# Indexer scores: two of eight heads summed by GpSimd from SBUF, six by VectorE

### Which function is being tuned?

```python
def mix_proj(x, g_pre, w_in, ln_g, ln_b):
    B, T = x.shape[0], x.shape[1]
    h = rms_norm(x, g_pre)
    p = h @ w_in
    q, k, v, iq, ik, iw, zu, zv = jnp.split(p, _split_points(), axis=-1)
    q = q.reshape(B, T, N_HEADS, HEAD_DIM)
    k = k.reshape(B, T, N_HEADS, HEAD_DIM)
    v = v.reshape(B, T, N_HEADS, HEAD_DIM)
    iq = iq.reshape(B, T, N_IDX_HEADS, IDX_DIM)
    iw = iw * (N_IDX_HEADS ** -0.5)
    u = jax.nn.gelu(zu)
    vg = layer_norm(jax.nn.gelu(zv), ln_g, ln_b).reshape(B, T, GMLP_GROUPS, GMLP_GROUP_DIM)
    return q, k, v, iq, ik, iw, u, vg

def dsa_attend(q, iq, iw, lim, k, v, ik, topk):
    """Indexer top-k selection then attention over gathered keys.
    q (B,T,H,D), iq (B,T,HI,DI), iw (B,T,HI), lim (T,) number of admissible keys per query,
    k/v (B,S,H,D), ik (B,S,DI)."""
    S = k.shape[1]
    idx_logits = jnp.einsum('bthe,bse->bths', iq.astype(jnp.float32), ik.astype(jnp.float32)) * (IDX_DIM ** -0.5)
    score = jnp.einsum('bth,bths->bts', iw.astype(jnp.float32), jax.nn.relu(idx_logits))
    admissible = jnp.arange(S, dtype=jnp.int32)[None, :] < lim[:, None]
    score = jnp.where(admissible[None], score, -jnp.inf)
    top_score, top_idx = lax.top_k(score, topk)
    valid = top_score > -jnp.inf
    gather = jax.vmap(lambda a, i: a[i])
    k_sel = gather(k, top_idx)
    v_sel = gather(v, top_idx)
    logits = jnp.einsum('bthd,btkhd->bthk', q.astype(jnp.float32), k_sel.astype(jnp.float32)) * (HEAD_DIM ** -0.5)
    logits = jnp.where(valid[:, :, None, :], logits, -jnp.inf)
    probs = jax.nn.softmax(logits, axis=-1)
    out = jnp.einsum('bthk,btkhd->bthd', probs, v_sel.astype(jnp.float32))
    return out.astype(q.dtype)

def mem_kv(mem, g_mem, w_mk, w_mv):
    B = mem.shape[0]
    m = rms_norm(mem, g_mem)
    mk = (m @ w_mk).reshape(B, N_MEM, MEM_HEADS, MEM_HEAD_DIM)
    mv = (m @ w_mv).reshape(B, N_MEM, MEM_HEADS, MEM_HEAD_DIM)
    return mk, mv
```

### Which lines change?

GpSimd now sums heads 0 and 1 of each tile. For these units ScalarE writes the relu to one of two SBUF buffers, not back to PSUM; GpSimd multiplies each by its head's weight and adds them into the tile's scores, and VectorE adds heads 2 to 7 after that. The two GpSimd units of a tile stand between later heads of the tile before it. TensorE reuses the banks of a GpSimd unit as soon as the relu is done. The second half of the memory value product moves from units 16 to 27 to units 26 to 37; the weights for it are split at other places (two before the units, two after the units 6 and 8). After units 48 to 51 TensorE makes one of the three column blocks of the first query projection, which project_select did before; the loads and splits of those weights are placed around GpSimd's sums.

```diff
--- before.py
+++ after.py
@@ -392,6 +392,7 @@
 
     nc, ps, sem = c.nc, c.ps, functools.partial(passing_sem, c)
     iq = c.iq_at.put("i_iq", [P, HEADS, T], F32R)
+    keys_at = m.at
     ikr = m.put("i_ikr", [IKW, KEYS])
     ikh = m.put("i_ikh", [P, KEYS], F32R)
     ikl = m.put("i_ikl", [P, KEYS], F32R)
@@ -399,18 +400,31 @@
     iws = m.put("i_iws", [P, NT, HEADS])
     cik = m.put("i_cik", [P, 2, HD])
     mkv = m.put("i_mkv", [P, 2, 512])
+    POOL_HEADS, BEGUN = 2, 3
+    rl = [Memory(nc, keys_at).put("i_rl0", [P, SEQ]), m.put("i_rl1", [P, SEQ])]
     cache_in, iq_hi, iq_lo, ikr_done = (sem("i_" + n) for n in ("cache_in", "iq_hi", "iq_lo", "ikr_done"))
     ctr_done, keys_hi, keys_lo, itr_done, ikn_done, iws_done = (sem("i_" + n) for n in ("ctr_done", "keys_hi", "keys_lo", "itr_done", "ikn_done", "iws_done"))
     mkv_mm, mkv_done, qk_done, relu_done, score_done, stores = (sem("i_" + n) for n in ("mkv_mm", "mkv_done", "qk_done", "relu_done", "score_done", "stores"))
     mkv_out = [sem(f"i_mkv_out{i}") for i in range(2)]
+    begun = sem("i_begun")
 
     tiles = by_features(c.w_in[0], C_IQ) + [c.w_in[0].rearrange("(k p) n -> p k n", p=P)[:, :, C_IK:C_IK + IKW]] + by_rows(c.w_mk[0]) + by_rows(c.w_mv[0])
     widths = [W] * 4 + [KD * IKW] + [W] * 8
     NW = len(tiles)
-    units = [(i, h) for i in SEL for h in range(HEADS)]
+    units = [(SEL[0], h) for h in range(POOL_HEADS)]
+    for i, then in zip(SEL, SEL[1:] + [None]):
+        for h in range(POOL_HEADS, HEADS):
+            units.append((i, h))
+            if then is not None and 0 <= h - POOL_HEADS - 2 < POOL_HEADS:
+                units.append((then, h - POOL_HEADS - 2))
+
+    def summed(u):
+
+        return sum(h >= POOL_HEADS for _, h in units[:u + 1])
 
     MKV = 3 * KD
-    mkv_at = (4, 4 + MKV // 2)
+    mkv_at = (4, 26)
+    QUERY_AT = 48
 
     def queries(r, j, hh):
 
@@ -432,19 +446,45 @@
                 o = (c.o_mkp, c.o_mvp)[u // 2][0, 0].rearrange("m h d -> m (h d)")
                 sync.wait_ge(mkv_done, u + 1)
                 sync.dma_start(o[(u % 2) * P:(u % 2 + 1) * P, :], mkv[:, u % 2, :]).then_inc(mkv_out[u % 2], 16)
-            for n, tile in enumerate(by_features(c.w_in[0], C_Q)):
-                c.w.load(sync, NW + n, tile)
+                if u == 2:
+                    for n in range(2):
+                        c.w.load(sync, NW + n, by_features(c.w_in[0], C_Q)[n])
+            for n in range(2, 4):
+                c.w.load(sync, NW + n, by_features(c.w_in[0], C_Q)[n])
             sync.wait_ge(stores, 32)
             for i in range(2):
                 sync.wait_ge(mkv_out[i], 32)
 
         @block.gpsimd
         def _(pool):
-            for n in range(AHEAD, NW):
+            def begin(k):
+
+                i = SEL[k]
+                r = rows_of(i)
+                sc = c.mask[0:r, MOFF[i]:MOFF[i] + LIM[i]]
+                pool.wait_ge(relu_done, units.index((i, 0)) + 1)
+                pool.tensor_scalar(sc, rl[0][0:r, 0:LIM[i]], iws[0:r, i, 0:1], None, ALU.mult).then_inc(begun, 1)
+                second = rl[1][0:r, 0:LIM[i]]
+                pool.wait_ge(relu_done, units.index((i, 1)) + 1)
+                pool.tensor_scalar(second, second, iws[0:r, i, 1:2], None, ALU.mult).then_inc(begun, 1)
+                pool.wait_ge(begun, BEGUN * k + 2)
+                pool.tensor_tensor(sc, sc, second, ALU.add).then_inc(begun, 1)
+
+            for n in range(AHEAD, NW - 2):
                 c.w.split_lo(pool, n, n % 4, width=widths[n])
-
+            pool.wait_ge(iws_done, 2)
+            begin(0)
+            c.w.split_lo(pool, NW - 2, (NW - 2) % 4, width=widths[NW - 2])
+            begin(1)
+            c.w.split_lo(pool, NW - 1, (NW - 1) % 4, width=widths[NW - 1])
+            for k in range(2, 5):
+                begin(k)
             c.w.wait_used(pool, NW)
-            for n in range(AHEAD):
+            c.w.split_both(pool, NW, 0)
+            begin(5)
+            c.w.split_both(pool, NW + 1, 1)
+            begin(6)
+            for n in range(2, AHEAD):
                 c.w.split_both(pool, NW + n, n)
 
         @block.scalar
@@ -473,6 +513,8 @@
             act.wait_ge(ikr_done, 4)
             for r in range(2):
                 act.activation(ikh[64 * r:64 * r + 64, :], ikr[0:HD, :], ACT.Copy).then_inc(keys_hi, 1)
+            split(9)
+            split(10)
             act.wait_ge(itr_done, 1)
             act.activation(ikn[:, 0:4, :], ps[:, 3, 0:4 * IKW].rearrange("p (t e) -> p t e", e=IKW), ACT.Copy).then_inc(ikn_done, 1)
             act.activation(ikn[:, 4:8, :], ps[:, 4, 0:4 * IKW].rearrange("p (t e) -> p t e", e=IKW), ACT.Copy).then_inc(ikn_done, 1)
@@ -494,10 +536,16 @@
                 act.wait_ge(qk_done, u + 1)
                 b = 1 + 2 * (u % 3)
                 s_ = ps[0:r, b:b + n, 0:LIM[i] // n]
-                act.activation(s_, s_, ACT.Relu).then_inc(relu_done, 1)
-
-                if u in (0, 2, 4, 6):
-                    split(9 + u // 2)
+                out = s_
+                if h < POOL_HEADS:
+                    k = SEL.index(i)
+                    if k:
+                        act.wait_ge(begun, BEGUN * (k - 1) + (1, 3)[h])
+                    out = rl[h][0:r, 0:LIM[i]].rearrange("p (b n) -> p b n", b=n)
+                act.activation(out, s_, ACT.Relu).then_inc(relu_done, 1)
+
+                if u in (6, 8):
+                    split(8 + u // 2)
                 for v in range(2):
                     if u == mkv_at[v] + MKV // 2 + 1:
                         mkv_leave(2 + v)
@@ -523,13 +571,15 @@
                 n = len(halves(LIM[i]))
                 sc = c.mask[0:r, MOFF[i]:MOFF[i] + LIM[i]].rearrange("p (b n) -> p b n", b=n)
                 relu = ps[0:r, 1 + 2 * (u % 3):1 + 2 * (u % 3) + n, 0:LIM[i] // n]
+                if h < POOL_HEADS:
+                    continue
                 dve.wait_ge(relu_done, u + 1)
-                if h == 0:
-                    dve.tensor_scalar(sc, relu, iws[0:r, i, 0:1], 0.0, ALU.mult, ALU.add).then_inc(score_done, 1)
+                if h == POOL_HEADS:
+                    dve.wait_ge(begun, BEGUN * (SEL.index(i) + 1))
                 else:
-                    dve.wait_ge(score_done, u)
-                    dve.scalar_tensor_tensor(out=sc, in0=relu, scalar=iws[0:r, i, h:h + 1],
-                                             in1=sc, op0=ALU.mult, op1=ALU.add).then_inc(score_done, 1)
+                    dve.wait_ge(score_done, summed(u) - 1)
+                dve.scalar_tensor_tensor(out=sc, in0=relu, scalar=iws[0:r, i, h:h + 1],
+                                         in1=sc, op0=ALU.mult, op1=ALU.add).then_inc(score_done, 1)
 
         @block.tensor
         def _(pe):
@@ -577,14 +627,21 @@
             pe.wait_ge(keys_lo, 2)
             for u, (i, h) in enumerate(units):
                 r = rows_of(i)
-                if u >= 3:
-                    pe.wait_ge(score_done, u - 2)
+                if u >= 3 and units[u - 3][1] < POOL_HEADS:
+                    pe.wait_ge(relu_done, u - 2)
+                elif u >= 3:
+                    pe.wait_ge(score_done, summed(u - 3))
                 k0 = 0 if i < NP else SEQ
                 for b, n in enumerate(halves(LIM[i])):
                     for q, keys in enumerate((ikh, ikl)):
                         last = pe.matmul(ps[0:r, 1 + 2 * (u % 3) + b, 0:n], iq[:, h, tok(i)], keys[:, k0 + b * n:k0 + b * n + n],
                                          start=(q == 0), stop=(q == 1))
                 last.then_inc(qk_done, 1)
+                if u == QUERY_AT:
+                    c.w.wait(pe, NW)
+                    pe.wait_ge(mkv_done, 3)
+                if QUERY_AT <= u < QUERY_AT + 4:
+                    gemm_features(c, pe, 0, 0, blocks=(0, ), ks=range(2 * (u - QUERY_AT), 2 * (u - QUERY_AT) + 2))
 
                 for v in range(2):
                     if mkv_at[v] <= u < mkv_at[v] + MKV // 2:
@@ -973,7 +1030,7 @@
                 c.w.wait(pe, n)
                 if n >= 2:
                     pe.wait_ge(feat_done, evac[n - 1])
-                gemm_features(c, pe, n % 4, 3 * (n % 2)).then_inc(c.w.used, 1)
+                gemm_features(c, pe, n % 4, 3 * (n % 2), blocks=range(n == 0, 3)).then_inc(c.w.used, 1)
             pe.wait_ge(tril_done, 1)
 
             pe.wait_ge(feat_done, evac[12])
```

### What did one profiled run look like?

One profiled execution on the slowest core, in us unless ns is written; L12 is line 12 of the kernel. 1 busy time (PEld: TensorE's weight loads), 2 busy tenths in 40 slices (PEclk: granted clock), 3 DMA queues, 4 the chain that ended last, 5 costly groups with the idle time before them and its releaser, 6 DMA issues. The chain is left out here.

```text
span 1572.5 us, 23248 instructions
## 1 busy us (share of the span) xinstructions
PE 1474.1 (94%) x8555; PEld 1275.9 (81%) x8555; DVE 1044.0 (66%) x1468; ACT 726.9 (46%) x1517; POOL 731.6 (47%) x533
## 2 busy tenths in 40 slices
PE   5988999999899988999989999999998899999996
PEld 4966999988666667889867999999997678887785
DVE  6438899999556546541747897777786368455567
ACT  6347567883566754232634442222222244444353
POOL 4333112107766625211032588788775336444364
PEclk9999999999899999999999999999999999999998
DMA  6222311112201005313043233344445953333256
GB/s 220 63 75 67 95 41 41 52 50 71 65 27 44 19 28 187 100 48 121 15 161 121 78 129 124 122 146 148 149 135 196 344 167 108 92 97 94 67 155 200
DMA packets 124333, 167.54 MB, mean 107 GB/s; under 512 B 9408, under 2 KB 68544, under 8 KB 124224
## 3 DMA queue, kind: packets, MB, share of 16 engines
q1 hardware_dynamic: 124224, 166.08, 32.8%
HBM read 117.41 MB, written 48.64 MB: 106 GB/s over the span
## 5 line engine op out<-in xcount | busy, mean ns | idle before, releaser
L160 POOL TENSOR_TENSOR w_lo_ring<-w_raw_ring,w_hi_ring 128x1024 fp32r<-128x1024 f32 (+1 forms) x37 | 92.8, 2512 | 226.2 <-ACT w_hi_ring L154 225.7
L2842 PE MATMUL ps<-w_hi_ring 128*128 128x512 f32 x448 | 177.2, 396 | 15.2 <-POOL w_lo_ring L2479 14.7
L2842 PE MATMUL ps<-w_hi_ring,w_lo_ring 128*128 128x512 f32 x448 | 176.2, 393 | 0.0
L2842 PE MATMUL ps<-w_lo_ring,w_hi_ring 128*128 128x512 f32 x448 | 176.2, 393 | 0.0
L2703 DVE TENSOR_TENSOR w_lo_ring<-w_raw_ring,w_hi_ring 128x512 fp32r<-128x512 f32 x112 | 90.3, 813 | 79.7 <-ACT w_hi_ring L2567 78.9
L2479 POOL TENSOR_TENSOR w_lo_ring<-f_w,w_hi_ring 128x512 fp32r<-128x512 f32 x64 | 91.8, 1439 | 108.7 <-ACT w_hi_ring L2573 108.5
L2567 ACT ACTIVATE w_hi_ring<-w_raw_ring 128x512 fp32r<-128x512 f32 x112 | 70.5, 629 | 125.3 <-PE ps L2842 106.7
L1091 DVE TENSOR_SCALAR_CACHE_REDUCE p_junk<-mask,p_cand 128x512 uint8<-128x512 f32 (+3 forms) x132 | 117.0, 942 | 12.3 <-DVE p_bits L1115 12.0
L191 PE MATMUL ps<-hth,w_hi_ring 128*128 128x384 f32 (+4 forms) x472 | 115.8, 333 | 4.9 <-PEq L1896 2.4
L2842 PEld LDWEIGHTS ps<-w_hi_ring 128*128 128x128 f32 x448 | 85.4, 191 | 36.8 <-issue 18.1
L191 PE MATMUL ps<-hth,w_lo_ring 128*128 128x384 f32 (+4 forms) x472 | 114.8, 331 | 0.0
(11 more groups left out here) (349 smaller groups left out, 4141.2 us busy)
## 6 DMA issues: line engine op xcount, KB each, us to landing
w_raw_ring<-hd SPq DMA_DIRECT2D x112, 256.0 KB, 2.7
w_raw_ring<-in_w SPq DMA_DIRECT2D x32, 512.0 KB, 4.6
hd<-f_mixed SPq DMA_DIRECT2D x64, 256.0 KB, 3.9
f_w<-in_w SPq DMA_DIRECT2D x16, 1024.0 KB, 8.3
w_raw_ring<-in_w_in SPq DMA_DIRECT2D x24, 512.0 KB, 3.8
hd<-f_hq SPq DMA_DIRECT2D x48, 256.0 KB, 4.8
n_xin<-in_x_prompt SPq DMA_DIRECT2D x8, 512.0 KB, 5.7
w_raw_ring<-in_w_o SPq DMA_DIRECT2D x8, 512.0 KB, 3.7
```

Source lines behind the costliest of these rows:

```text
L160: pool.tensor_tensor(self.lo[:, slot, 0:width], self.raw[:, g % 2, 0:width], self.hi[:, slot, 0:width].bitcast(F32), ALU.subtract).then_in ...
L2842: last = pe.matmul(ps[:, 4 * (i % 2) + t, :], a, b, start=(i not in (2, 6) and j == 0 and x == 0), stop=(j == NJ - 1 and x == 2), skip_gro ...
```

### How long did it take before?

| what | value |
|---|---|
| time, median of 3 runs | 1574.55 us (1572.58 to 1575.33) |
| the profiled execution: time, span | 1574.27 us, 1572.5 us |
| mean granted TensorE clock, share of full speed | 0.984 |
| busy in the span: TensorE, VectorE, ScalarE, GpSimd | 1474.1, 1044.0, 726.9, 731.6 us |
| first to last score operation on VectorE | starts from 99.0 to 161.0 us |

### What did the forecast say?

VectorE, busy 46.63 of 55 us, was taken to set the pace: the stage's 62 us become about 52, 2 are lost ahead and at the end, so 8 us are gained, giving 1566.5 us, range 1560.5 to 1572.

### What happened to the run time?

Run time went up by 1.1%.

The changed kernel took 1592.68 us (median of 4 runs, 1591.04 to 1595.78) against 1574.94 us (4 runs, 1572.58 to 1575.94): the ratio is 1.0114, with a 95% interval of 1.0101 to 1.0127. It is 17.7 us slower. The profiled execution took 1595.78 us.

The account below looks back on a forecast made before the run.

Parts of the forecast that it names:

- What bounds the stage: Score stage: VectorE sets the pace, busy 46.63 of 55 us ahead of ScalarE's 37.76; 14 of 56 operations, 12.4 us, leave it.
- The price of GpSimd's sum: GpSimd at 1024 keys: two products and an addition take some 4.5 us, 3.5 us of them after the second relu.
- The waits: VectorE waits for GpSimd's sums about 1 us a tile, about 4 us at the second, some 8 to 9 us together.
- The gain: Score stage: 62 us become about 52, hardly under 50; after 2 us lost ahead and at the end, 8 us gained.
- The smaller terms: Around the score stage: splits moved ahead cost about 2 us, the last splits 1 to 2 us, the moved query block nothing.
- The two splits ahead of the units: Start of the score stage: two weight splits moved ahead of ScalarE's first units cost about 2 us there.
- GpSimd's last two splits: End of the function: the next stage's last two weights, 2 x 3.4 us after the last sum, may hold it 1 to 2 us.
- The moved query block: Leaves the next stage, where TensorE is always busy but VectorE is too, 118 of 130 us; counted as nothing.
- The way to the other side: Score stage: GpSimd's operations take twice as long beside VectorE, every tile waits 4 us or more, 1580 us; slower: 0.04.

### Why was the prediction wrong?

It forecast 1566.5 us, faster by 8; the change made the kernel 17.7 us slower, from 1574.94 to 1592.68.

The main cause is GpSimd's sum of two heads, 8.0 us at 1024 keys, for which VectorE waits at six of the seven tiles, 18.7 us in all. Because only three units fit into PSUM, TensorE fills them with heads for VectorE and stops until the sum is done; the relus of the next tile's GpSimd heads are not made meanwhile, and where GpSimd has no split to do its next sum starts late as well. VectorE's last score started 18.7 us later than before. With the sum put back on VectorE and everything else of the change kept, the ratio to the kernel before was 0.9979 in place of 1.0114. With the sums unchanged but made a tile earlier, beside VectorE's work, it was 1.0025. With the sums shortened to 4.6 us and left in their place it was 1.004. So length and place act together, and each taken away alone returns most of the loss.

Step by step:

- **What bounds the stage: half right.** VectorE was taken to set the pace. Before the change it had 49.6 us of work in 62 us and ran without idle time from 135.7 us to the end of the stage, but TensorE, which the prediction left out of that comparison, was as busy: 47.35 of 55 us beside VectorE's 46.63. That 14 operations, 12.4 us, would leave VectorE was right: its scores are 42 operations after the change.
- **The price of GpSimd's sum: the first step that failed.** The prediction took a product at the price of a copy, 1.04 us for 128x1024, and a tile's sum at 4.5 us. The product took 2.85 us and the sum 8.0 us. GpSimd's multiplication by one number per partition took this long written as one operation; written with a second operation that adds 0.0 it took 1.13 us, and the sum 4.6 us, what the prediction had assumed. The trace before held no such product of one operation on a wide tile, only an instruction with two operations, at 0.77 us (median) for 128x512. The Trainium skill, page "GPSIMD Engine Reference", section "Engine selection", says that GpSimd's one-input operations run at roughly line rate and its two-input ones about twice as slowly as VectorE's; at 128x1024 the traces agree for the copy (1.04 us), the product with two operations (1.13 us) and the addition (2.34 us), beside 1.28 us for VectorE's score operation on that shape, and not for the product with one operation (2.85 us).
- **The waits: the second step that failed.** The prediction gave 1 us a tile and 4 us at the second, 8 to 9 us in all. VectorE waited 18.7 us for the sums, of them 5.9 us at the first tile, for which the prediction had no wait, and 4.9 us at the tile with 1024 keys. But the larger miss is that the wait was priced on VectorE alone, as if the relus came meanwhile. They did not: VectorE's waits for relus were to fall below 10.7 us and rose to 20.4 us, as TensorE waited at each tile for a free place. Even with the price that the prediction assumed (sums of 4.6 us, by the second operation) the kernel was 0.4% slower and not faster, so the price alone does not explain the miss.
- **The gain: too large.** The prediction let the stage shrink from 62 to about 52 us and put its floor at 50. With GpSimd's products left out altogether, VectorE's scores still took from 104.2 to 161.8 us, 17.5 us of it waiting for relus, with TensorE busy for over 18 of 20 us. The stage was shorter by some 5 us but started 5.2 us later, 3.3 us of it waiting for the first tile's sum. Such a kernel was at 0.998 of the time before, no better than with all eight heads on VectorE (0.9979). So the 12.4 us taken from VectorE gave the total nothing beyond that. What held back the relus, TensorE's own work or the three places, was not tested.
- **The smaller terms held, but for one.** The two splits ahead of the units were put at 2 us of later start: with the sum on VectorE the first score starts 2.2 us later than before. GpSimd's last two splits were to hold the function's end for 1 to 2 us; they ended at 178.99 us, ahead of VectorE's last score, and held nothing. The moved query block was counted as nothing. With the sum on VectorE the last score starts 0.9 us earlier than before and the kernel is 0.21% faster, 3.3 us, so the block may give some 2 us, an estimate; no run moved it alone.
- **The way to the other side was named, with the wrong cause.** The prediction's strongest case against itself was GpSimd at twice the assumed durations when it runs beside VectorE, with waits of 4 us a tile and a time of 1580 us. It has the direction right and falls 12.7 us short of the measured time. Only the products grew, to 2.7 times; the addition took its 2.34 us. And VectorE's work beside them was not why: of the two products at 1024 keys one ran mostly beside VectorE's work and took 2.85 us, the other ran almost wholly while VectorE waited and took 2.84 us; with the second operation a product in the same place took 1.13 us.

How much of the loss is the length and how much the place cannot be split into a sum: each repair removes part of the same wait (11.7 and 14 us of 17.7). No run had both. What part the lower granted clock after TensorE's waits makes up stays open too.

### What carries over to other kernels?

Before work goes to another engine, find out which buffers hold back the engine that feeds both: with three PSUM places a slow consumer stopped the producer for everyone, and the side engine's latency was paid at nearly every tile until its share was produced a whole tile ahead. Price an operation from a row of the same engine, operation and form; a copy is no price for a product. When the next engine is nearly as busy (here TensorE with 47.35 us beside VectorE's 46.63 of 55), expect little from taking a quarter of the work off the first: even with the side engine's work cut to an addition, this kernel gained 0.2%.

### What did the runs show of the hardware?

A GpSimd tensor_scalar with one operation (times a number per partition) on float32 in SBUF took 1.57 us at 128x512 and 2.85 us at 128x1024; with a second operation (plus 0.0) it took 0.70 and 1.13 us. The instruction with more arithmetic was 2.2 to 2.5 times faster. Why is open: no run varied anything but the second operation.
